# HGRN scores and stream outputs as quarters of 32 stationary columns, and two joined pairs whose parts stand directly behind each other

### Which function is being tuned?

```python
def step(s, blk):
    qc, kc, ic, lfc = blk
    bcum = jnp.cumsum(lfc, axis=2)
    diff = bcum[:, :, :, None, :] - bcum[:, :, None, :, :]
    decay = jnp.where(mask[:, :, None], jnp.exp(jnp.minimum(diff, 0.0)), 0.0)
    scores = jnp.einsum('bhtk,bhsk,bhtsk->bhts', qc, kc, decay)
    o = (jnp.einsum('bhts,bhsv->bhtv', scores, ic)
         + jnp.einsum('bhtk,bhkv->bhtv', qc * jnp.exp(bcum), s))
    b_last = bcum[:, :, -1]
    s = (jnp.exp(b_last)[..., None] * s
         + jnp.einsum('bhsk,bhsv->bhkv', kc * jnp.exp(b_last[:, :, None] - bcum), ic))
    return s, o
```

### What does the change do?

- `scores`, except level 0 of head 0: each chunk's 128 x 128 product becomes four of 32 stationary and 32 moving columns, the four diagonal 32-blocks of the result. What lies outside them is not computed any more.
- `joined`: for pairs 2 and 4 each chunk's product becomes four, 32 stationary columns with the 48 moving columns of the same quarter. For pair 6 it is four products of stationary quarters 0, 1, 2 and 0 with two, two, one and one planes of 32 columns. Pair 2 of head 0 stays whole.
- the streams' outputs: each stream's product becomes four of 32 stationary columns, with the same 16 moving columns.
- the order: the piece of a projection that stood between part A and part B of pair 2, and the one between those of pair 4 (two row steps in heads 0 to 5, one elsewhere), now stand ahead of part A. Pair 6 keeps its order.

```diff
+            QUARTERS = [slice(a, a + BLK) for a in range(0, P, BLK)]
+            LAST_PLANES = ((0, slice(3, 6, 2)), (1, slice(1, 5, 3)), (2, slice(2, 3)), (0, slice(0, 1)))
+            def planes(v):
+                return v.rearrange("p (f m) -> p f m", f=6)
+            def near_scores(out, h, c, quarters=QUARTERS):
+                k, q = KRS[h % 2][:, c * P:(c + 1) * P], QFS[h % 2][:, c * P:(c + 1) * P]
+                for own in quarters:
+                    ins = nc.tensor.matmul(out[own, own], k[:, own], q[:, own], start=True, stop=True)
+                return ins
...
                 for c in range(TCH):
-                    a = slice(c * P, (c + 1) * P)
-                    ins = nc.tensor.matmul(chunk(what, c), KRS[h % 2][:, a], QFS[h % 2][:, a], start=True, stop=True)
+                    ins = near_scores(chunk(what, c), h, c, QUARTERS if l or h else (slice(0, P),))
...
-                    ins = nc.tensor.matmul(joined_out(l, part, c - c0)[:, 0:WIDE], KRS[h % 2][:, c * P:(c + 1) * P], q,
-                                           start=True, stop=True)
+                    out, k = joined_out(l, part, c - c0)[:, 0:WIDE], KRS[h % 2][:, c * P:(c + 1) * P]
+                    if h == 0 and l == JOINED[0]:
+                        ins = nc.tensor.matmul(out, k, q, start=True, stop=True)
+                    elif l == JOINED[-1]:
+                        for j, of in LAST_PLANES:
+                            own = QUARTERS[j]
+                            ins = nc.tensor.matmul(planes(out)[own, of], k[:, own], planes(q)[:, of], start=True, stop=True)
+                    else:
+                        for own, of in zip(QUARTERS, [slice(a, a + WIDE // 4) for a in range(0, WIDE, WIDE // 4)]):
+                            ins = nc.tensor.matmul(out[own, of], k[:, own], q[:, of], start=True, stop=True)
...
-                    ins = nc.tensor.matmul(chunk("O", PCH)[:, b * NS:(b + 1) * NS], SIN[:, b, :],
-                                           q[:, a:a + NS], start=False, stop=True, skip_group_check=True)
+                    for own in QUARTERS:
+                        ins = nc.tensor.matmul(chunk("O", PCH)[own, b * NS:(b + 1) * NS], SIN[:, b, own],
+                                               q[:, a:a + NS], start=False, stop=True, skip_group_check=True)
...
+                part("V", h + 1, 0, 1)
                 joined(2, "A", h)
-                part("V", h + 1, 0, 1)
                 joined(2, "B", h)
...
                 part("V", h + 1, 3, 6)
+                part("V", h + 1, 6, KD)
                 joined(4, "A", h)
-                part("V", h + 1, 6, KD)
                 joined(4, "B", h)
```

More of the change, by code:

```diff
@@ L1660, in joined @@
                     q = wide(h, part)[:, (c - c0) * WIDE:(c - c0 + 1) * WIDE]
-                    ins = nc.tensor.matmul(joined_out(l, part, c - c0)[:, 0:WIDE], KRS[h % 2][:, c * P:(c + 1) * P], q,
-                                           start=True, stop=True)
+                    out, k = joined_out(l, part, c - c0)[:, 0:WIDE], KRS[h % 2][:, c * P:(c + 1) * P]
[8 more added lines that the diff above has]
+                            ins = nc.tensor.matmul(out[own, of], k[:, own], q[:, of], start=True, stop=True)
                 if (l, part) == (JOINED[1], "B"):
-                    a = slice(PCH * P, T)
-                    ins = nc.tensor.matmul(joined_out(l, part, PCH - c0)[:, 0:P], KRS[h % 2][:, a], QFS[h % 2][:, a],
-                                           start=True, stop=True)
+                    ins = near_scores(joined_out(l, part, PCH - c0)[:, 0:P], h, PCH)
                 ins.then_inc(s_full, 1)
@@ L1786, in _ @@
             part("V", h + 1, 6, KD)
+            part("F", h + 1, 0, 1)
             joined(2, "A", h)
-            part("F", h + 1, 0, 1)
             joined(2, "B", h)
             part("F", h + 1, 1, 4)
+            part("F", h + 1, 4, 5)
             joined(4, "A", h)
-            part("F", h + 1, 4, 5)
             joined(4, "B", h)
@@ L1813, in _ @@
             part("G", h - 1, 5, KD)
+            part("G", h, 0, 1)
             joined(2, "A", h)
-            part("G", h, 0, 1)
             joined(2, "B", h)
@@ L1819, in _ @@
             part("G", h, 2, 4)
+            part("G", h, 4, 5)
             joined(4, "A", h)
-            part("G", h, 4, 5)
             joined(4, "B", h)
```

### What does the profiler show before the change?

One profiled execution on the slowest core, in us unless ns is written; L12 is line 12 of the kernel. 1 busy time (PEld: TensorE's weight loads), 2 busy tenths in 40 slices (PEclk: granted clock), 3 DMA queues, 4 the chain that ended last, 5 costly groups with the idle time before them and its releaser, 6 DMA issues.

```text
span 2659.3 us, 46160 instructions
## 1 busy us (share of the span) xinstructions
PE 2612.0 (98%) x18796; PEld 2563.5 (96%) x18796; DVE 2185.4 (82%) x2653; ACT 963.5 (36%) x1593; POOL 1494.2 (56%) x1184
## 2 busy tenths in 40 slices
PE   8999999999999999999999999999999999999998
PEld 8999899999999999999999999989999999999998
DVE  8887778999999898776777777896899999989875
ACT  4012635444444334331222122132444444442433
POOL 4224576777777579762111212127577777765995
PEclk9999999999999999999999999999999999999999
DMA  5333252222111523131111111115322221243231
GB/s 161 66 72 57 100 201 103 70 75 74 69 70 72 215 92 119 54 131 33 42 49 41 49 42 49 41 65 189 137 75 75 75 73 69 74 189 111 84 102 72
DMA packets 162402, 235.08 MB, mean 88 GB/s; under 512 B 77584, under 2 KB 112400, under 8 KB 162192
## 3 DMA queue, kind: packets, MB, share of 16 engines
q1 hardware_dynamic: 81680, 158.36, 17.9%
q10 hardware_dynamic: 80512, 73.78, 8.4%
HBM read 172.91 MB, written 59.20 MB: 87 GB/s over the span
## 4 chain that ended last, share of the span: by engine, by line
PE 91%; DVE 6%; issue 1%; ACT 0%; POOL 0%; DMA 0%; DVEq 0%; ACTq 0%; POOLq 0%
PE BANKS L1283 37%; PE BANKS L1377 13%; PE BANKS L1605 13%; PE BANKS L1243 13%; PE BANKS L1879 3%; PE BANKS L1661 2%; PE BANKS L1422 2%; PE BANKS L1649 1%; PE BANKS L1564 1%; DVE XL L2617 1%; PE BANKS L1716 1%; DVE HGA L3241 1%; PE BANKS L1735 1%; DVE XB_B L3083 1%; PE BANKS L1706 1%
## 5 line engine op out<-in xcount | busy, mean ns | idle before, releaser
L1283 PE MATMUL BANKS<-XB_A,OPS 128*128 128x288 f32 x3432 | 511.2, 297 | 0.0
L1283 PEld LDWEIGHTS BANKS<-XB_A,OPS 128*128 128x128 f32 x3432 | 473.4, 189 | 3.6 <-issue 1.0
L1283 PE MATMUL BANKS<-XB_B,OPS 128*128 128x288 f32 x2904 | 437.2, 296 | 0.0
L998 POOL TENSOR_TENSOR SMALL<-WRAW 128x1 f32<-128x1 f32 x76 | 20.4, 268 | 696.5 <-PE BANKS L1605 455.5
L1283 PEld LDWEIGHTS BANKS<-XB_B,OPS 128*128 128x128 f32 x2904 | 404.1, 189 | 0.0
L3032 DVE SCALAR_TENSOR_TENSOR C<-U,HGA,C 128x1168 f32<-128x1168 f32 x176 | 274.1, 1578 | 36.0 <-ACT C L2283 34.5
L1028 POOL TENSOR_TENSOR OPS<-RAW,OPS 128x512 fp32r<-128x512 f32 x126 | 164.3, 1317 | 200.4 <-ACT OPS L2190 200.4
L1028 POOL TENSOR_TENSOR OPS<-TMP,OPS 128x512 fp32r<-128x512 f32 x168 | 223.2, 1339 | 50.9 <-ACT OPS L2190 50.9
L3104 DVE TENSOR_TENSOR X<-BANKS,X 128x576 f32<-128x576 f32 x224 | 167.8, 750 | 68.0 <-PE BANKS L1377 67.8
L2190 ACT ACTIVATE OPS<-TMP 128x512 fp32r<-128x512 f32 x168 | 106.2, 633 | 283.9 <-POOL TMP L1022 180.6
L1001 POOL TENSOR_TENSOR WL<-WRAW,WH 128x1024 fp32r<-128x1024 f32 x76 | 189.3, 2491 | 6.1
(11 more groups left out here) (368 smaller groups left out, 5981.7 us busy)
## 6 DMA issues: line engine op xcount, KB each, us to landing
RAW<-in_w SPq DMA_DIRECT2D x84, 512.0 KB, 4.2
WRAW<-in_w SPq DMA_DIRECT2D x68, 512.0 KB, 3.6
g_kept<-C ACTq DMA_DIRECT2D x44, 512.0 KB, 2.6
x_kept<-X ACTq DMA_DIRECT2D x24, 576.0 KB, 3.0
XB_BF<-x_kept SPq DMA_DIRECT2D x16, 576.0 KB, 7.8
XB_BF<-g_kept SPq DMA_DIRECT2D x32, 288.0 KB, 4.8
WAY_BF<-g_kept SPq DMA_DIRECT2D x32, 288.0 KB, 4.8
WRAW<-in_w SPq DMA_DIRECT2D x32, 256.0 KB, 3.0
```

The lines of the kernel that those rows point to most:

```text
L1283: ins = nc.tensor.matmul(out[:, cols], w[:, a, p, :], x[:, b, cols], start=s in OPENS and p == 0 and q == 0, stop=p == PAIRS - 1 and q == ...
```

### How long did it take before?

| | |
|---|---|
| median of 3 runs | 2660.12 us (2658.79 to 2665.41) |
| profiled execution | 2661.12 us |
| its span, first to last instruction | 2659.3 us |
| mean granted TensorE clock | 0.996 |
| PE busy | 2612.0 us (98%), 18796 matmuls |
| PEld (weight loads) busy | 2563.5 us (96%) |
| DVE (VectorE) busy | 2185.4 us (82%) |
| ACT (ScalarE) busy | 963.5 us (36%) |
| POOL (GpSimd) busy | 1494.2 us (56%) |

### What was predicted before the run?

TensorE was taken to bound the kernel, with 91% of the chain. Five middle heads at 3.95 us (19.8) plus heads 0, 6 and 7 (2.6, 2.7, 1.2) gave 26.2 us saved, hence 2634 us, range 2620 to 2658.

### Did it help?

The kernel now needs 0.67% less time.

The changed kernel takes 2642.25 us (median of 4 runs, 2641.3 to 2645.95) where the kernel before took 2659.45 beside it: ratio 0.9933, 95% interval 0.9916 to 0.9951, 17.2 us. Forecast were 26.2, and 2634 us. The time lies in the stated range (2620 to 2658) and just inside rival A's own (2624 to 2643). Its profiled execution took 2641.86 us (span 2640.1, mean clock 0.993 against 0.996).

A forecast was written before the change was run, and what follows sets the result against it.

The forecast's parts named there:

- rival A: The forecast itself: four tiles abreast and VectorE's bank reads uncovered; own range 2624 to 2643 us; chance 0.60.
- The price of a quarter: Four quarters take 32 ns in scores and streams, 42 in `joined`, plus 0.32 us a block for entry and exit.
- B: Quartered blocks: column tiles advance only two at a time, steps double to 64 and 84 ns; 2646 us; chance 0.15.
- C: Instruction supply sets TensorE's pace: at 29 ns a pair 2672 us, chance 0.10; at the 25 ns floor 2658, chance 0.07.
- E: Quarters do not overlap at all, load and stream take 57 ns a pair or more; about 2760 us; chance 0.02.
- Head 0: First scores and first pair stay whole; second scores gain 1.1 us, the uncovered read loses 1.5; 2.6 us saved in all.
- A middle head: Heads 1 to 5: scores, first pair and waits save 0.95 us, second pair 1.63, third 0.42, streams 0.95; 3.95 each.
- rival D: All TensorE savings land because VectorE's steps are less tightly placed than read; 2605 us; chance 0.06.
- The wait at `part("V")`: At the V projection's first step TensorE waits, uncovered, for VectorE to read G's banks; near 1.4 us in each head.
- The granted clock: TensorE's granted clock should stay at 1.00 in the middle heads, as it does around the convolution's tiles.
- Head 6: Waits for VectorE at the first pair; faster scores advance VectorE, which then holds back the third pair; saves 2.7 us.
- Head 7: Led by VectorE, busy 59.5 of 70 us, to the end of its chain; saves 1.2 us.

The follow-up runs named there:

- order-alone kernel: The kernel before with the new order of both pairs alone, all products whole: 2674.34 us, ratio 1.0062.
- pair 2 ahead: The changed kernel with both parts of the first joined pair ahead of the next projection's step 0 instead of behind it: 2627.15 us, ratio 0.9881.
- the late split: The changed kernel with pair 2's old order, plus GpSimd's last weight-unit split waiting until VectorE has written head 7's streams' values: 2630.25 us, ratio 0.9885.

### Why was the prediction right, and where it was not?

- **The price of a quarter** held. Four quarters take 32 ns in the first half of a scores block, 35 averaged over the whole of it, and 42.5 in the first pair, for 32 and 42 forecast. A scores block, from 1355.63 to the fourth group behind less three groups of 0.52, takes 0.86 us, both parts of the first pair 1.02. The forecast's 0.90 and 1.08 count the entry too, and ahead of the first scores block (1350.69) and of the first pair the last group lasts 0.62 us instead of 0.52. With that they are 0.96 and 1.12. Rivals B, C and E fall with these steps: B wants 64 and 84 ns, C at its two rates at least 100 for four pairs, E 57 a pair. With them falls, for these tiles, what the Trainium skill says in "TensorE: Matmul & The Clock Gate", Part 3, "The mechanism", on loads and row groups, and the floor of about 25 ns in the same page's section "Wait — 56ns, not 53.3ns?": at 0.76 us for 72 it is 10.6 ns a pair at most.
- **Head 0** gained 1.6 us up to its keys, as forecast. **A middle head** held term by term: scores, first pair and read 0.97 us for 0.95, second pair 1.64 for 1.63, third 0.43 for 0.42 (0.47 by the kernel that undoes it), streams 0.92 for 0.95 (by the kernel that has them alone). The second scores block waits for the pick, as foretold (0.79 us), and rival D, in which all savings land, falls with that wait and the next.
- **The wait at `part("V")`** was forecast near 1.4 us and is 1.34, and the sum had it in. What the forecast did not ask is whether the move is worth making. It is a loss in every head: 0.38 us in a middle one, and 12 us in all by the medians, falls of the clock included.
- **The granted clock** is the step that failed: it "should stay at 1.00 in these heads", by the rows of a convolution burst, where nothing waits. Head 4 lost 1.46 us by it, and head 6 had two of its falls. It is not a matter of the profiled execution alone: the four executions of the changed kernel have a mean granted clock of 0.992 to 0.994, fifteen of the kernel before 0.996 to 0.998. The forecast had put the stand of 1.4 us into the sum, but no cost and no chance for what the clock does behind it.
- **Head 6** was to gain 2.7 us and lost 1.1. With pair 2's order back it gains 4.4, so the first change of order and what follows it cost 5.5 us there. In the order-alone kernel, with no fall in that head, it loses 1.4. How the other 4 divide between two falls and the longer stands (2.56, 0.76 and 1.69 us) was not separated.
- **Head 7** was to gain 1.2 us and lost 1.35. It was rightly called VectorE's, but not costed on VectorE's own rows. The move keeps VectorE idle for 2.23 us ahead of its picks, since part A comes later, and GpSimd's split slid onto two critical products (3.0 us). In the kernel before the same split met a product of 0.25 us and made it 1.09.
- **The sum.** By the traces the last output step comes 18.85 us earlier, 0.9 of it ahead of head 0's first scores, which the change doesn't touch: 17.9 of the 26.2 us. (These are the two profiled executions, which differ by 19.3 us where the medians differ by 17.2.) Of the missing 8.3 are 1.5 in head 4, 3.8 in head 6, 2.6 in head 7 and 0.4 behind it.

### What carries over to other kernels?

When a product must follow another into the same banks, the time of the read-out passed in this kernel whatever TensorE did, so price an order by what it puts between the two: here 0.7 us of block vanished there, and was paid in full anywhere else. An engine made faster moves everything that it releases; look where the transfers and the other engines' work will fall then, above all in the stages that it doesn't lead. And where a forecast adds a stand to the engine with a granted clock, count the clock as a cost with a chance.

### What did the runs show of the hardware?

Four column tiles of 32 run abreast, 72 pairs in 0.76 us, although the program gives both passes of one tile ahead of the next tile's. Which pass runs beside which the trace doesn't tell.

TensorE's clock fell to the 1.2 GHz level in or behind a stand, in heads 1 to 6 for less than 4 us each time, but not behind each stand. In the fourteen traces every fall between 1195 and 1795 us lies in a stand or shortly behind one, and the shortest of these stands is 1.34 us. Stands of 0.74 us were never followed by a fall in heads 1 to 5 of four kernels, those of 0.77 to 0.92 us not in four others. Of the five stands of 1.34 us in these heads one was followed by a fall in the changed kernel, and two with pair 6 whole. Four kernels have the same stand of 2.1 us in head 6, and the clock fell behind it in three: with both orders back, with pair 2 ahead, and with the late split. It stayed with pair 2's order back alone. The late split and pair 2's order back have the same instructions on TensorE up to there. First the kernel with the late split, where the clock fell, then the one without it, where it stayed:

```profile
1650.19 0.74 PE L1686 MATMUL BANKS<-X,HGA 128*32 128x48 f32 x40 [2.09 <-DVE HGA L3244]
...
1649.60:1653.80 4.20, 3.61 (x49) 3.21 (x49) 4.17 (x10) 0.00 (x0) 2.37 (x1) 0.62 0.18 35
```

```profile
1648.72 0.63 PE L1684 MATMUL BANKS<-X,HGA 128*32 128x48 f32 x40 [2.08 <-DVE HGA L3242]
...
1648.00:1652.00 4.00, 3.26 (x82) 2.60 (x83) 3.97 (x10) 0.00 (x0) 2.51 (x2) 1.00 0.10 17
```

So a stand makes a fall possible and doesn't decide it. What decides stays open; no run fills a stand with work of no use to see whether the clock then stays. Falls would also explain why the median of the late split doesn't show its 3 us. The mean clocks of its executions fit that (above), but four executions don't prove it.
